# Which gate jobs of an input projection stand between the attention steps, and which behind the pooling jobs

## The chip, the cores and the metric

The kernel runs on one core of a Trainium2 chip. The metric is the device time of one launch in microseconds (us). Five engines work side by side, each with its own queue of instructions that it takes strictly in order: TensorE (PE; its weight loads stand in the trace as PEld), VectorE (DVE), ScalarE (ACT), GpSimd (POOL) and SyncE (SP, which here only issues transfers). They wait for one another through counters (semaphores) that an instruction raises when it ends.

## What is computed

One layer of a hybrid decoder for 256 prompt tokens and 8 sequences of 8 new tokens each (320 rows in all). Cut to the part that matters here:

```
z = x @ w_in + b_in                      # 320 x 4096: u | q | k | v | gate_pool | gate_attn
A = pool_mixer(u)                        # trailing means over 2/4/8/16 tokens, per-group map
a = softmax(q1 k1) - lambda*softmax(q2 k2)       # 4 heads; prompt, and 8 sequences with cached pages
B = RMSNorm_per_head(a @ v) * (1 - lambda_init)
merged = sigmoid(gate_pool) * (A @ w_pool_br) + sigmoid(gate_attn) * (B @ w_attn_br)
x1 = LN1(alpha*x + merged @ w_o)
x2 = LN2(alpha*x1 + HMoE(x1))            # 32 experts
x3 = LN3(alpha*x2 + sigmoid(x2 @ w_ple_gate + b) * (p @ w_ple))
```

## The kernel before

**The input projection as jobs.** The 4096 columns of `z` are cut into 32 jobs of 128 columns: 4 for u, 12 for q, k and v, 16 for the gates. A job `j` passes three engines. ACT's `high(j + 4)` (line 549) rounds 128 columns of weights into `w_high`, one of four buffers; DVE's `low(j)` (line 830) puts the rest, weight minus rounded weight, into `w_low`, also one of four; PE's `z_job(j)` (line 1355) makes 24 matmuls of 128 x 320 (8 depth slices by three products of high and low parts) into `bank[j % 2]`. PE waits for `wl_set >= j + 1`, so for `low(j)`, and for `z_out >= j - 1`, so for ACT having read the bank's former contents. ACT's own `z_job(j)` reads the bank: a plain bias add for q, k, v (line 567) and u (lines 573 and 574), a Sigmoid for a gate (line 578); then it does `high(j + 4)`. Weights come as 16 units of two jobs each, in the order `W_IN_ORDER`, into six slots of `ring`; a slot is loaded anew when the two `low`s that read it are done.

**The attention steps.** A loop over `i` from 0 to 13 is written out on PE, ACT and DVE. Steps 0 to 3 make the scores of one prompt head each; steps 4 to 11 those of one of the eight sequences each, and later parts of a sequence's work follow in later steps. A sequence step `i` on PE holds, in this order: `sample_scores(i - 4)` (lines 1423, 1424), `sample_values(i - 6)` (1449, 1452), `sample_fold(i - 5)` (1436, 1437), `keys(i - 3, 0)` (1409), the first half of a gate job (12 matmuls), `keys(i - 3, 1)` (1409 again), the second half of the job. `keys(s, n)` turns the cached key page `n` of sequence `s` into `bank[5]`. Page 0 is copied from there by ACT (line 619), page 1 by DVE (line 933), into `k_t`. There is one `bank[5]` and one `k_t`: `keys(s, 1)` waits for ACT's copy (`kt_a`), and the scores of the next step wait for both copies (`kt_a`, `kt_v`). POOL loads key and value pages, two sequences ahead (line 451). ACT's Exp of a sequence is line 613; DVE's work on the scores is lines 909 to 927; line 919 copies what `sample_fold` made, for `sample_values`.

**Behind the steps.** PE does the u jobs and, between them, turns the attention outputs (`turn_outputs`, line 1460). When DVE has put these into `oT`, POOL squares them (line 472). PE sums the squares (`ms`, line 1507, four heads), ACT takes the root (line 641), DVE the reciprocal (line 963), then the product `yaT` (line 967). POOL meanwhile, once the sums are made and u is out, adds the trailing windows (lines 485 to 492), DVE makes the differences `dT` (lines 975, 976), PE the per-group map (`yp`, line 1522). ACT rounds both branch inputs (`ya_high`, line 646, behind its last gate job; `yp_high`, line 650), DVE makes their low parts (`ya_low`, line 984; `yp_low`, line 987), and PE starts the branch matmuls (line 1536, 192 of them), which need all of these. The stages behind, output projection, layer norm, routing, 32 experts, each start from what the stage ahead gives.

In the kernel before, jobs 0 to 11 are q, k and v and stand ahead of the steps; gate jobs 12 to 23 stand in steps 0 to 11, one each; 24 to 27 are the u jobs; the gate jobs 28 to 31 stand behind `ms`, and PE's next work, the turning of the new u rows (line 1513), behind those.

## Time and profile before

| what | us |
|---|---|
| median of 3 runs | 644.64 (643.95 to 645.83) |
| span of the profiled execution, first to last instruction | 639.8 |
| PE busy | 547.1 (86%) |
| DVE busy | 294.9 (46%) |
| ACT busy | 213.7 (33%) |
| POOL busy | 62.1 (10%) |

The profiled execution has only its span; the median is 4.8 us longer, which is what lies around the first and the last instruction together with the spread from run to run. Of the chain of work that ended last PE holds 61%, DMA 14%, DVE 10%. Times in rows are microseconds from the start of the span. In the timeline rows the columns are start, duration, engine, line, operation, what is written and read, and in brackets the idle time of the engine ahead of the row and what ended it.

### The profile page before, as it was taken

The numbers are of one execution on the slowest core, as the hardware profiler recorded it, in microseconds if no ns is written. First come the engines' busy times: TensorE is split into PE (matmuls) and PEld (weight loads), VectorE is DVE, ScalarE is ACT, GpSimd is POOL, SyncE is SP. The second block draws the span as 40 slices with busy tenths as digits, with TensorE's granted clock in tenths as the row PEclk, the third lists the DMA queues.
The fourth block names the chain that finished last, engine by engine and source line by source line (L and its number), as shares of the span: only waits on it lengthen the run. The fifth ranks groups of instructions, "written<-read, shape, count | busy, mean of one in ns | idle before, by whom it ended". The sixth has DMA issues, their size and how long they took to land.

```text
span 639.8 us, 9483 instructions
## 1 busy us (share of the span) xinstructions
PE 547.1 (86%) x3616; PEld 394.1 (62%) x3616; DVE 294.9 (46%) x605; ACT 213.7 (33%) x372; POOL 62.1 (10%) x89
## 2 busy tenths in 40 slices
PE   3999789999969799399989797787796999679991
PEld 3999689889959787387545453333443544354770
DVE  3443866663799666784213222222121212148866
ACT  4344887773643511213111111111011131152333
POOL 2000013311643200300000000000000000000021
PEclk9999999999999899559989999999898899979996
DMA  8995257762436401960999999999999999930001
GB/s 293 361 305 174 72 160 219 243 208 83 148 132 216 133 0 57 365 235 26 363 364 365 367 368 368 368 367 365 364 366 368 377 366 364 362 120 0 2 33 49
DMA packets 108987, 151.86 MB, mean 237 GB/s; under 512 B 3088, under 2 KB 93397, under 8 KB 108816
## 3 DMA queue, kind: packets, MB, share of 16 engines
q1 hardware_dynamic: 104402, 137.72, 64.1%
q0 software_dynamic: 3728, 12.08, 5.9%
q10 hardware_dynamic: 822, 1.59, 0.7%
q8 instruction: 23, 0.38, 0.2%
q14 instruction: 12, 0.10, 0.0%
HBM read 148.59 MB, written 2.90 MB: 237 GB/s over the span
## 4 chain that ended last, share of the span: by engine, by line
PE 61%; DMA 14%; DVE 10%; issue 5%; SPq 4%; DVEq 3%; ACT 2%; POOL 0%; POOLq 0%; ACTq 0%
PE bank L1355 14%; DMA ring<-in_w_up_dram 13%; PE bank L1631 11%; PE bank L1334 9%; PE bank L1536 4%; PE bank L1740 3%; PE bank L1646 3%; SPq L405 3%; DVEq L1199 3%; PE bank L1596 2%; PE bank L1653 2%; PE bank L1313 1%; PE bank L1694 1%; DVE arena L963 1%; PE bank L1409 1%
## 5 line engine op out<-in xcount | busy, mean ns | idle before, releaser
L1631 PE MATMUL bank<-ring,arena 128*64 128x256 f32 x1024 | 131.0, 401 | 15.6 <-DMA ring<-in_w_up_dram 15.5
L1631 PEld LDWEIGHTS bank<-ring,arena 128*64 128x64 f32 x1024 | 75.3, 142 | 68.8 <-issue 40.4
L1175 DVE COPY arena<-bank 128x512 f32 x32 | 22.1, 692 | 162.7 <-PE bank L1653 162.7
L1355 PE MATMUL bank<-x_high,w_high 128*128 128x320 f32 x256 | 82.5, 322 | 2.7 <-DVE w_low L830 2.7
L1355 PE MATMUL bank<-x_low,w_high 128*128 128x320 f32 x256 | 80.2, 313 | 0.0
L1355 PE MATMUL bank<-x_high,w_low 128*128 128x320 f32 x256 | 80.0, 313 | 0.0
L1646 PE MATMUL bank<-ring,arena 128*64 128x512 f32 x256 | 62.9, 612 | 0.0
L830 DVE TENSOR_TENSOR w_low<-ring,w_high 128x1024 fp32r<-128x1024 f32 x32 | 39.9, 1253 | 32.2 <-ACT w_high L549 32.1
L1355 PEld LDWEIGHTS bank<-x_high,w_high 128*128 128x128 f32 x256 | 49.2, 192 | 3.3 <-issue 3.1
L1355 PEld LDWEIGHTS bank<-x_low,w_high 128*128 128x128 f32 x256 | 49.2, 192 | 0.1
L1355 PEld LDWEIGHTS bank<-x_high,w_low 128*128 128x128 f32 x256 | 49.0, 192 | 0.0
L728 ACT COPY arena<-bank 128x512 f32<-128x512 f32 x32 | 18.7, 586 | 71.6 <-PE bank L1646 71.6
L528 POOL TENSOR_TENSOR arena<-arena 128x512 f32<-128x512 f32 (+1 forms) x6 | 7.7, 1288 | 355.6 <-ACT arena L780 355.6
L724 ACT COPY arena<-bank 128x128 f32<-128x128 f32 x32 | 8.5, 265 | 82.6 <-PE bank L1639 82.6
L549 ACT CAST w_high<-ring 128x1024 fp32r<-128x1024 f32 x32 | 33.0, 1040 | 1.9 <-DMA ring<-in_w_in_dram 1.9
L1646 PEld LDWEIGHTS bank<-ring,arena 128*64 128x64 f32 x256 | 15.9, 139 | 24.8 <-issue 24.7
L1168 DVE TENSOR_TENSOR arena<-bank,arena 128x128 f32<-128x128 f32 x32 | 9.3, 292 | 44.0 <-issue 39.3
L719 ACT ACTIVATE arena<-bank 128x128 f32<-128x128 f32 x32 | 8.9, 277 | 59.7 <-PE bank L1631 59.7
L1639 PE MATMUL bank<-cst,arena 128*128 128x128 f32 x32 | 11.1, 345 | 17.3 <-DVE arena L1170 17.3
L1639 PEld LDWEIGHTS bank<-cst,arena 128*128 128x128 f32 x32 | 4.6, 144 | 31.7 <-DVE arena L1170 20.7
L1653 PEld LDWEIGHTS bank<-cst,arena 128*128 128x128 f32 x128 | 14.3, 147 | 14.8 <-issue 12.7
L1653 PE MATMUL bank<-cst,arena 128*128 128x128 f32 x128 | 22.4, 300 | 1.1 <-ACT arena L728 1.1
(284 smaller groups left out, 914.9 us busy)
## 6 DMA issues: line engine op xcount, KB each, us to landing
ring<-in_w_gate_dram SPq DMA_DIRECT2D x32, 1024.0 KB, 11.3
ring<-in_w_up_dram SPq DMA_DIRECT2D x32, 1024.0 KB, 13.5
ring<-in_w_down_dram SPq DMA_DIRECT2D x32, 1024.0 KB, 12.1
ring<-in_w_in_dram SPq DMA_DIRECT2D x16, 1024.0 KB, 9.8
arena<-in_cache_k_dram POOLq DMA_DIRECT2D x16, 256.0 KB, 4.1
arena<-in_cache_v_dram POOLq DMA_DIRECT2D x16, 256.0 KB, 3.4
ring<-in_w_o_dram SPq DMA_DIRECT2D x4, 1024.0 KB, 6.1
ring<-in_w_ple_gate_dram SPq DMA_DIRECT2D x4, 1024.0 KB, 12.6
```

The source lines that it names most:

```text
L405: sp.dma_start(unit(slot, k), src).then_inc(w_in_slot[slot], 16)
L549: nc.scalar.copy(w_high[:, j % 4], unit(slot_of(j // 2), KD)[:, :, P * (j % 2):P * (j % 2 + 1)]).then_inc(wh_set, 1)
L830: V.tensor_tensor(w_low[:, j % 4], unit(slot_of(j // 2), KD)[:, :, P * (j % 2):P * (j % 2 + 1)], w_high[:, j % 4].bitcast(F32), ALU.subtra ...
L1175: V.tensor_copy(YsT[:, :, bass.ds(place, WIN)].rearrange("p (d c) n -> p c d n", d=2), b[:, :].rearrange("p (c d n) -> p c d n", c=4, d=2) ...
L1199: return dve.value_load(start_i[0:1, 0, bass.ds(e, 1)], min_val=0, max_val=PAIRS)
L1334: last = mm(b[0:x.shape[1], 256 * q0:256 * q1].rearrange("p (s n) -> p s n", n=256), x, w[:, 2 * hf + q0:2 * hf + q1, k, :], start=(n == 0 ...
L1355: last = mm(bank[j % 2][:, 0:T], w[:, j % 4, k, :], x[:, k, :], start=(k == n == 0), stop=(k == KD - 1 and n == 2))
L1536: last = mm(bank[2 * w + n % 2][:, 0:T], wp[:, j % 4, 4 * w + k, :], yp_[:, k, :], start=(k == m == 0), stop=(k == 3 and m == 2))
L1631: last = mm(b[WIN * f:WIN * (f + 1), 0:256].rearrange("p (s n) -> p s n", s=2), x[:, WIN * k:WIN * (k + 1)], w[:, :, k, P * f:P * (f + 1)] ...
L1646: last = mm(bank[3][WIN * d:WIN * (d + 1), :], hT[:, WIN * f:WIN * (f + 1)], unit(slot, 2)[:, f, 512 * d:512 * (d + 1)], start=(f == 0), s ...
L1653: last = nc.tensor.transpose(b[:, P * c:P * (c + 1)], y_s[:, P * c:P * (c + 1)], ident)
L1740: last = mm(bank[6 + j % 2][p0:p0 + ROWS[t], :], Pj[:, n, P * t:P * t + ROWS[t]], Yj[:, n, 512 * hf:512 * (hf + 1)], start=(n == 0), stop= ...
```

## The change

Gate jobs 12 to 19 now stand in the attention steps: one whole job in each of steps 0 to 3, and half a job in each of steps 4 to 11, so that a job takes two steps. In steps 4 to 10 that half stands ahead of `keys(i - 3, 1)`, and nothing stands behind it in the step. Jobs 20 to 23 are u. Eight gate jobs, 24 to 31, come behind: 24 ahead of `ms`, 25 to 31 behind it. `W_IN_ORDER` brings the units of u two places earlier. ACT does its part of a job in the step where the job ends (5, 7, 9, 11), DVE's `low` likewise. Behind the steps DVE's `low(27)` now stands behind the second reciprocal, `low(28)` behind the fourth, `low(29)` behind `yaT`, `low(30)` and `low(31)` between the differences.

```diff
@@ -41,7 +41,7 @@
 RING = 12
 FRONT = 6
 
-W_IN_ORDER = [2, 3, 4, 5, 6, 7, 8, 9, 10, 11, 12, 13, 0, 1, 14, 15]
+W_IN_ORDER = [2, 3, 4, 5, 6, 7, 8, 9, 10, 11, 0, 1, 12, 13, 14, 15]
 U_BRANCH = 16
 U_WO = 20
 U_EXPERT = 24
@@ -51,6 +51,20 @@
 U_GATE = U_LATE + 12
 
 Z_JOBS = 32
+FIRST_GATE, FIRST_U, LATE_GATE = 12, 20, 24
+
+
+def z_parts(i):
+
+    if i < 4:
+        return [(FIRST_GATE + i, 0), (FIRST_GATE + i, 1)]
+    if i < 12:
+        return [(FIRST_GATE + 4 + (i - 4) // 2, i % 2)]
+    return []
+
+
+def z_ended(i):
+    return [j for j, half in z_parts(i) if half == 1]
 
 
 def slot_of(i):
...
@@ -628,18 +642,18 @@
                     n = i // 2 - 2
                     act.wait_ge(pv_ps, 2 * n + 2)
                     nc.scalar.copy(oT[:, 2 * n:2 * n + 2, 0:PROMPT], bank[6 + n][:, :].rearrange("p (h q) -> p h q", h=2)).then_inc(op_out, 1)
-                if i < 12:
-                    z_job(12 + i)
+                for j in z_ended(i):
+                    z_job(j)
             act.wait_ge(spv_ps, SEQS)
             nc.scalar.copy(os_raw[:, 1, :], bank[7][:, :]).then_inc(or_set, 1)
-            for j in range(24, 28):
+            for j in range(FIRST_U, LATE_GATE + 1):
                 z_job(j)
 
             act.wait_ge(ms_ps, 4)
             act.wait_ge(spv_ps, SEQS)
             for h in range(H):
                 nc.scalar.activation(rs[:, h, :], bank[2 + h][:, 0:T], ACT.Sqrt, bias=eps[:, :], scale=1.0 / P).then_inc(std_set, 1)
-            for j in range(28, 32):
+            for j in range(LATE_GATE + 1, Z_JOBS):
                 z_job(j)
 
             act.wait_ge(ya_set, 1)
@@ -883,7 +897,8 @@
                             last = V.tensor_reduce(mx[:, b, 2 * c + q:2 * c + q + 1], s_p[:, 2 * b + c, 128 * q:128 + 256 * q], AX.X, ALU.max)
                     link(last)
                     V.tensor_scalar(nmx[:, b, :], mx[:, b, :], -1.0, None, ALU.mult).then_inc(sc_max, 1)
-                    low(15 + i)
+                    for j in z_ended(i):
+                        low(j + 3)
 
                     dve.wait_ge(sc_exp, i + 1)
                     link(V.reciprocal(rr[:, b, :], sm[:, b, :]))
@@ -936,7 +951,8 @@
                         dve.wait_ge(v_ps, t + 1)
                         V.tensor_copy(v_tm[0:ROWS[t], t, :], bank[5 + t][0:ROWS[t], :]).then_inc(v_out, 1)
                 if i >= 4:
-                    low(15 + i)
+                    for j in z_ended(i):
+                        low(j + 3)
             def sample_outputs(n):
 
                 dve.wait_ge(ot_ps, n + 1)
@@ -950,10 +966,11 @@
             for g in range(GROUPS):
                 last = V.tensor_copy(lvS[0][:, g, :, 0:15], bank[5][:, 120 * g:120 * (g + 1)].rearrange("p (s j) -> p s j", s=SEQS))
             last.then_inc(st_set, 1)
+            low(FIRST_U + 3)
             sample_outputs(1)
-            for j in range(29, Z_JOBS):
+            for j in range(LATE_GATE, LATE_GATE + 3):
                 low(j)
-            dve.wait_ge(z_out, 28)
+            dve.wait_ge(z_out, LATE_GATE)
             for g in range(GROUPS):
                 last = V.tensor_copy(u_new[:, g, :].rearrange("p (s j) -> p s j", s=SEQS), lvS[0][:, g, :, 15:23])
             last.then_inc(unew_set, 1)
@@ -961,11 +978,13 @@
             for h in range(H):
                 dve.wait_ge(std_set, h + 1)
                 last = V.reciprocal(rs[:, h, :], rs[:, h, :])
+                if h % 2 == 1:
+                    low(LATE_GATE + 3 + h // 2)
             link(last)
             dve.wait_ge(os_out, 2 * H)
             dve.wait_ge(op_out, 2)
             V.scalar_tensor_tensor(yaT[:], oT[:], gs[:, :], rs[:], ALU.mult, ALU.mult).then_inc(ya_set, 1)
-            low(Z_JOBS)
+            low(LATE_GATE + 5)
 
             dve.wait_ge(ko_set, TILES)
             dve.wait_ge(stored, 64)
@@ -975,6 +994,9 @@
                 V.scalar_tensor_tensor(dT[:, g, 0:PROMPT], lvP[lev][:, g, 15:271], 1.0 / 2 ** (g + 1), lvP[0][:, g, 15:271], ALU.mult, ALU.subtract)
                 V.scalar_tensor_tensor(dT[:, g, PROMPT:T].rearrange("p (s j) -> p s j", s=SEQS), lvS[lev][:, g, :, 15:23],
                                        1.0 / 2 ** (g + 1), lvS[0][:, g, :, 15:23], ALU.mult, ALU.subtract).then_inc(d_set, 1)
+                if g < 2:
+                    low(LATE_GATE + 6 + g)
+            low(Z_JOBS)
 
             for n, r in ((0, 15), (1, 64)):
                 dve.wait_ge(u_ps, n + 1)
@@ -1343,17 +1365,22 @@
             nc.tensor.transpose(bank[6][:, 0:41], vec[:, :], ident[0:41, 0:41]).then_inc(vec_ps, 1)
             pe.wait_ge(xl_set, 6)
 
-            def z_job(j, halfway=None):
-
-                pe.wait_ge(wl_set, j + 1)
-                if j >= 2:
-                    pe.wait_ge(z_out, j - 1)
-                for k in range(KD):
-                    if k == KD // 2 and halfway:
-                        halfway()
+            def z_part(j, half):
+
+                if half == 0:
+                    pe.wait_ge(wl_set, j + 1)
+                    if j >= 2:
+                        pe.wait_ge(z_out, j - 1)
+                for k in range(KD // 2 * half, KD // 2 * (half + 1)):
                     for n, (w, x) in enumerate(((w_high, x_high), (w_high, x_low), (w_low, x_high))):
                         last = mm(bank[j % 2][:, 0:T], w[:, j % 4, k, :], x[:, k, :], start=(k == n == 0), stop=(k == KD - 1 and n == 2))
-                last.then_inc(z_ps, 1)
+                if half == 1:
+                    last.then_inc(z_ps, 1)
+
+            def z_job(j):
+
+                z_part(j, 0)
+                z_part(j, 1)
 
             z_job(0)
             pe.wait_ge(col_set, 2)
@@ -1476,8 +1503,12 @@
                     sample_fold(i - 5)
                 if 3 <= i < 11:
                     keys(i - 3, 0)
-                if i < 12:
-                    z_job(12 + i, (lambda: keys(i - 3, 1)) if 3 <= i < 11 else None)
+                for n, (j, half) in enumerate(z_parts(i)):
+                    if i == 3 and n == 1:
+                        keys(0, 1)
+                    z_part(j, half)
+                if 4 <= i < 11:
+                    keys(i - 3, 1)
                 if i == 0:
                     pe.wait_ge(z_out, 12)
                     for t in range(TILES):
@@ -1494,9 +1525,9 @@
             for g in range(GROUPS):
                 last = nc.tensor.transpose(bank[5][:, 120 * g:120 * (g + 1)], state[0:120, P * g:P * (g + 1)], ident[0:120, 0:120])
             last.then_inc(st_ps, 1)
-            z_job(24)
+            z_job(FIRST_U)
             turn_outputs(1)
-            for j in range(25, 28):
+            for j in range(FIRST_U + 1, LATE_GATE + 1):
                 z_job(j)
             pe.wait_ge(sq_set, 1)
             pe.wait_ge(st_set, 1)
@@ -1505,7 +1536,7 @@
             pe.wait_ge(kt_v, SEQS)
             for h in range(H):
                 mm(bank[2 + h][:, 0:T], ones[:, :], sq[:, h, :], start=True, stop=True).then_inc(ms_ps, 1)
-            for j in range(28, Z_JOBS):
+            for j in range(LATE_GATE + 1, Z_JOBS):
                 z_job(j)
             pe.wait_ge(std_set, H)
             pe.wait_ge(unew_set, 1)
```

On PE, sequence step 6 (before) and 6 (changed): L1355 and L1376 are matmuls of a gate job, L1409 and L1436 the turning of a key page, L1423 and L1450 the scores of a sequence. Before:

```order
L1355 MATMUL bank<-x_low,w_high 128x320
L1355 MATMUL bank<-x_high,w_low 128x320
L1409 MATMUL bank<-cst,arena 128x128 x4
L1355 MATMUL bank<-x_high,w_high 128x320
L1355 MATMUL bank<-x_low,w_high 128x320
L1355 MATMUL bank<-x_high,w_low 128x320
```

And in the changed kernel:

```order
L1376 MATMUL bank<-x_low,w_high 128x320
L1376 MATMUL bank<-x_high,w_low 128x320
L1436 MATMUL bank<-cst,arena 128x128 x4
L1450 MATMUL bank<-arena 32x256
L1451 MATMUL bank<-arena 32x64
L1450 MATMUL bank<-arena 32x256
```

The twelve matmuls behind the second key page are gone; the scores, which read the copies of both key pages, now stand directly behind its turning.

On DVE, from the last three `low`s behind the outputs (L830, L844) over the copies of u (L958, L975), the reciprocals (L963, L980) and `yaT` (L967, L986) to the differences (L975 and L976; L994 and L995). Before:

```order
L830 TENSOR_TENSOR w_low<-ring,w_high 128x1024 x3
L958 COPY arena<-arena 128x64 x4
L963 RECIPROCAL arena<-arena 128x320 x4
L967 SCALAR_TENSOR_TENSOR arena<-arena,small 128x1280
L837 TENSOR_TENSOR w_low<-ring,w_high 128x512 x2
L975 SCALAR_TENSOR_TENSOR arena<-arena 128x256
L976 SCALAR_TENSOR_TENSOR arena<-arena 128x64
```

And in the changed kernel:

```order
L844 TENSOR_TENSOR w_low<-ring,w_high 128x1024 x3
L975 COPY arena<-arena 128x64 x4
L980 RECIPROCAL arena<-arena 128x320 x2
L844 TENSOR_TENSOR w_low<-ring,w_high 128x1024
L980 RECIPROCAL arena<-arena 128x320 x2
L844 TENSOR_TENSOR w_low<-ring,w_high 128x1024
L986 SCALAR_TENSOR_TENSOR arena<-arena,small 128x1280
L844 TENSOR_TENSOR w_low<-ring,w_high 128x1024
L994 SCALAR_TENSOR_TENSOR arena<-arena 128x256
L995 SCALAR_TENSOR_TENSOR arena<-arena 128x64
L844 TENSOR_TENSOR w_low<-ring,w_high 128x1024
L994 SCALAR_TENSOR_TENSOR arena<-arena 128x256
```

Before, no `low` of a gate job stands between the first reciprocal and the last difference; now there are five, two of them among the reciprocals.

On ACT, from the end of the u jobs to the roots (L641, L655): L578 and L592 are the Sigmoid of a gate job, L549 and L563 the rounding of weights. Before:

```order
L573 ACTIVATE arena<-bank,col 128x256
L574 ACTIVATE arena<-bank,col 128x8x8
L549 CAST w_high<-ring 128x1024
L641 ACT_TABLE_LOAD
L641 ACTIVATE arena<-bank,small 128x320 x4
L578 ACT_TABLE_LOAD
L578 ACTIVATE arena<-bank,col 128x320
L559 CAST w_high<-ring 128x512 x2
```

And in the changed kernel:

```order
L587 ACTIVATE arena<-bank,col 128x256
L588 ACTIVATE arena<-bank,col 128x8x8
L563 CAST w_high<-ring 128x1024
L592 ACTIVATE arena<-bank,col 128x320
L563 CAST w_high<-ring 128x1024
L655 ACT_TABLE_LOAD
L655 ACTIVATE arena<-bank,small 128x320 x4
L592 ACT_TABLE_LOAD
L592 ACTIVATE arena<-bank,col 128x320
L563 CAST w_high<-ring 128x1024
```

One gate job now stands ahead of the roots, and seven, not four, between them and the rounding of `yaT` (L646 and L660).

## Rows read from the trace of the kernel before

**Rows 1.** Table of stretches, of all engines: start and end, busy time (instructions), clock

```profile
core 0: us, PE busy (x) PEld busy (x) DVE busy (x) ACT busy (x) POOL busy (x), PEclk, DMA share, GB/s
104.34:111.17 6.83, 6.83 (x80) 6.02 (x79) 4.05 (x12) 5.64 (x8) 2.71 (x6) 1.00 0.76 216
163.00:180.30 17.30, 17.28 (x114) 16.28 (x112) 15.41 (x11) 11.48 (x20) 10.96 (x19) 1.00 0.32 105
180.30:188.00 7.70, 2.50 (x9) 1.58 (x10) 7.70 (x18) 3.96 (x7) 4.34 (x7) 1.00 0.34 110
```

**Rows 2.** Timeline of TensorE's weight loads, a sequence step with its start and the next

```profile
104.34 0.18 PEld L1423 LDWEIGHTS bank<-arena 128*32 128x32 f32 x8 [0.19 <-issue]
...
108.74 0.50 PEld L1409 LDWEIGHTS bank<-cst,arena 128*128 128x128 f32 x4
109.21 0.19 PEld L1355 LDWEIGHTS bank<-x_high,w_high 128*128 128x128 f32 x1
...
111.17 0.18 PEld L1423 LDWEIGHTS bank<-arena 128*32 128x32 f32 x8 [0.19 <-issue]
```

**Rows 3.** Chain of work that ended last: start, duration, engine, line; three jobs

```profile
152.61 10.58 PE bank L1355 x72
```

**Rows 4.** Timeline of ScalarE and VectorE in the same step

```profile
107.23 0.56 ACT L613 ACTIVATE arena<-arena,small 128x320 f32<-128x320 f32 x1
...
109.52 0.69 DVE L933 COPY arena<-bank 128x512 f32<-128x512 f32 x1 [0.82 <-PE bank L1409]
110.12 1.22 DVE L830 TENSOR_TENSOR w_low<-ring,w_high 128x1024 fp32r<-128x1024 f32 x1
```

**Rows 5.** Timeline of VectorE and TensorE, step 13: a wait for a copy

```profile
146.42 0.17 DVE L920 COPY arena<-bank 64x32 f32<-64x32 f32 x1
...
146.64 0.38 PEld L1449 LDWEIGHTS bank<-arena 128*32 128x32 f32 x16 [0.52 <-DVE arena L920]
```

**Rows 6.** Timeline of VectorE and TensorE, step 4 and the start of step 5

```profile
95.99 0.69 DVE L933 COPY arena<-bank 128x512 f32<-128x512 f32 x1 [0.40 <-PE bank L1409]
...
97.41 0.33 PEld L1396 LDWEIGHTS bank<-arena 128*128 128x128 f32 x2
...
98.31 0.18 PEld L1423 LDWEIGHTS bank<-arena 128*32 128x32 f32 x8
```

**Rows 7.** Page loads of line 451: one issue of keys, and all landings

```profile
111.82 0.54 POOL L451 DMA_DIRECT2D arena<-in_cache_k_dram  x1 [0.59 <-issue]
...
DMA to landing us min/median/max: 2.8/3.9/7.8
```

**Rows 8.** Timeline of TensorE: sums of squares, u rows, first branch matmul

```profile
163.01 2.31 PE L1507 MATMUL bank<-arena,ones 128*128 128x320 f32 x8
...
179.24 0.60 PE L1513 MATMUL bank<-cst,arena 128*15 128x128 f32 x4
...
187.89 0.38 PE L1536 MATMUL bank<-yp_high,w_high 128*128 128x320 f32 x1 [3.40 <-issue]
```

**Rows 9.** Timeline of VectorE behind the steps

```profile
166.10 4.00 DVE L958 COPY arena<-arena 128x64 f32<-128x64 f32 x1
...
170.51 8.18 DVE L963 RECIPROCAL arena<-arena 128x320 f32<-128x320 f32 x4
...
184.48 1.47 DVE L984 TENSOR_TENSOR ya_low<-arena,ya_high 128x1280 fp32r<-128x1280 f32 x1
185.88 1.91 DVE L987 SCALAR_TENSOR_TENSOR yp_low<-bank,col,yp_high 128x320 fp32r<-128x320 f32 x4
```

**Rows 10.** Timeline of ScalarE behind the steps: roots, rounding of yaT

```profile
166.13 1.78 ACT L641 ACTIVATE arena<-bank,small 128x320 f32<-128x320 f32 x4
...
180.90 1.26 ACT L646 CAST ya_high<-arena 128x1280 fp32r<-128x1280 f32 x1
```

**Rows 11.** VectorE and GpSimd at the same time

```profile
157.82 2.28 DVE L830 TENSOR_TENSOR w_low<-ring,w_high 128x1024 fp32r<-128x1024 f32 x1 [1.20 <-ACT w_high L549]
...
166.74 2.00 POOL L485 TENSOR_TENSOR arena<-arena 128x1080 f32<-128x1080 f32 x1
```

More of the change, by code:

```diff
@@ L479, in _ @@
             pool.dma_start(w_grp[:], a["w_pool_grp"].rearrange("l g c e -> c (l g) e")).then_inc(wgrp_here, 16)
-            pool.wait_ge(z_out, 28)
+            pool.wait_ge(z_out, LATE_GATE)
             pool.wait_ge(st_set, 1)
@@ L564, in z_job @@
                 b = bank[j % 2]
-                if j < 12:
+                if j < FIRST_GATE:
                     dst = (qT, kT, vT)[j // 4][:, j % 4, :]
                     nc.scalar.activation(dst, b[:, 0:T], ACT.Identity, bias=col[:, 4 + j:5 + j]).then_inc(z_out, 1)
-                elif 24 <= j < 28:
-                    g = j - 24
+                elif FIRST_U <= j < LATE_GATE:
+                    g = j - FIRST_U
                     if g == 0:
@@ L576, in z_job @@
                 else:
-                    g = j - 12 if j < 24 else j - 16
+                    g = j - FIRST_GATE if j < FIRST_U else j - 16
                     nc.scalar.activation(gT[:, g, :], b[:, 0:T], ACT.Sigmoid, bias=col[:, 16 + g:17 + g]).then_inc(z_out, 1)
```

## The prediction

> **What bounds the kernel now.** I read the chain of waits first (which engine holds the time), then the table of stretches (is that engine full there), then the timelines of one attention step and of the part behind the steps.
>
> In the attention steps TensorE is the bound. In step 6 it is busy for 6.83 of 6.83 us, at a granted clock of 1.00, that is the upper level of 2.4 GHz; VectorE has 4.05 us of work in the same stretch and ScalarE 5.64 [rows 1]. The next scores begin 6.83 us behind these [rows 2]. Behind the u jobs TensorE is full as well, from the sums of squares to the u rows (17.28 of 17.30 us); then comes the one place where it idles, 2.50 us of work in 7.70 [rows 1], until the first branch matmul at 187.89 [rows 8]. So the idle time that a reordering could fill is 5.2 us in all, between 180.3 and 187.9. Everything behind 187.89 waits for the branch matmuls, and none of its work is touched: I carry a shift of that moment to the end one to one. No other price is needed then; the work added is nothing, since jobs, casts and `low`s keep their number and size.
>
> **Part 1: four jobs leave the steps.** Three jobs in a row take 10.58 us for 72 matmuls [rows 3]: 0.147 us each, 1.76 for half a job, 3.53 for one. Eight steps lose half a job each, 14.1 us of TensorE.
>
> That half was a cover. Before, the second key page is turned at 108.74, TensorE goes on at 109.21 with the second half of the job [rows 2], and VectorE copies the page out from 109.52, for 0.69 us [rows 4], beside it. In the changed kernel the scores stand directly behind the turning and need that copy. A wait of TensorE for a copy of VectorE ends 0.05 us behind it (146.59 to 146.64) [rows 5]. So the scores of step 7 would begin at 109.52 + 0.69 + 0.05 = 110.26, 5.92 us behind those of step 6, and not 5.07: a step gains 0.91, not 1.76, and TensorE waits 0.85 us.
>
> Is anything else then later than that copy? ScalarE's Exp begins at 107.23 here [rows 4], 2.9 us into the step, because it first rounds weights for a job; with a Sigmoid in every second step only it comes no later, and its copy of page 0 follows it. VectorE's `low`, 1.22 us [rows 4], stays behind the copy in steps 5, 7, 9 and 11 and delays only the next softmax, by some 0.2 us, which TensorE reads a step later. I take 0.
>
> Step by step: steps 5 to 10 gain 0.91 each, 5.5 us. In step 4 the values of the last prompt head (97.41 to 98.31) stand between the turning and the scores. They come 1.76 earlier and would end at 96.55; the copy ends at 95.99 + 0.69 + 0.05 = 96.73 [rows 6]. The gain is 1.58. Step 11 turns no keys and gains its whole 1.76. Sum: 8.8 us of 14.1. The bounds for the wait: the copy alone, 0.69, gives 9.8; the 0.2 us of the late softmax added gives 7.6.
>
> **Part 2: four more jobs behind.** All of it counts from the sums of squares, at 163.01 before [rows 8]. One job, 24, now stands ahead of them: they begin at 163.01 - 8.8 + 3.53 = 157.75. From them to the u rows TensorE had 16.23 us (163.01 to 179.24), four jobs of 14.1 and 2.1 for the sums. Job 25 begins at 159.85, job 27 could at 166.9.
>
> Now VectorE. The roots began 3.12 us behind the sums (166.13 against 163.01), and four take 1.78 [rows 10]: the first is ready at 157.75 + 3.12 + 0.44 = 161.3. Before, the reciprocals did not begin with it but at 170.51, because a copy of the new u rows hung for 4.00 us [rows 9], while GpSimd added windows (from 166.74) [rows 11]. Now these copies come when the last u job is done, at 157.75 - 3.53 = 154.2, ahead of the windows, so the reciprocals begin at 161.3. Four take 8.18 us [rows 9], 2.05 each: two end at 165.4, `low(27)` (1.22) at 166.6, in time for job 27 at 166.9. The other two end at 170.7, `low(28)` at 171.9 at the earliest. TensorE has ended job 27 at 170.4 and needs `low(28)`: it waits 1.5 us. That is new; before, no `low` stood among the reciprocals.
>
> What a `low` costs beside GpSimd is open. GpSimd's windows begin 3.73 us behind the start of the sums [rows 8, 11], so at 161.5, with 10.96 us of GpSimd work in the old stretch [rows 1]: both `low`s fall into it. One `low` beside GpSimd took 2.28 us instead of 1.22 [rows 4, 11], 1.06 more; the copy named hung for 4.00. I take the `low`'s own row, once, for `low(28)`: a wait of 2.5 us. The bounds are 1.5, and 5.3 if `low(27)` hangs like the copy (3.8 more in all, when the windows are over).
>
> The Trainium skill ("SBUF — State Buffer", section on the two separate sides) says that VectorE with two SBUF inputs and GpSimd exclude each other on one port pair, and that the one that comes first holds it for its whole instruction. By that a `low` would wait for one GpSimd instruction, 2.00 us at most here [rows 11], and the sum's upper end would be 3.5, not 5.3; the copy's 4.00 us is longer than any one of them, so I keep the row.
>
> With 2.5 the u rows begin at 159.85 + 7 x 3.53 + 2.5 = 187.05, 7.8 later than before.
>
> **Part 3: from the u rows to the branch.** Before, 8.65 us (179.24 to 187.89), in which VectorE's late chain was the cause. Now the reciprocals end at 171.7, `low(28)` at 172.9; VectorE's rows from there to `ya_low` took 5.8 us (178.69 to 184.48) [rows 9], and with `low(29)` to `low(31)`, 3.7 more, they are done by 182.4, ahead of the last job's end; `low(29)` has the 3.53 us of job 28 as its cover. What is last is ScalarE, which rounds `yaT` only behind the last Sigmoid and its weights: that ended 2.92 us behind the last job (180.90 + 1.26 against 179.24) [rows 8, 10]. Then VectorE's `ya_low`, 1.40 to the next row, and the four `yp_low`, 1.91 [rows 9], and 0.1 to TensorE as before (187.79 to 187.89): 6.35 us. The per-group map (2.4 us at most, the busy time of the stretch) [rows 1] and its rounding lie beside this. The gain is 2.3.
>
> **The sum.** +14.1 - 8.8 + 2.5 - 2.3 = +5.5 us at the first branch matmul. The profiled execution would have a span of 645.3, and the median 644.64 + 5.5 = 650.2, with the same 4.8 us around it. Put otherwise: 5.3 us of new waits in the steps and 2.5 behind them are bought with 2.3 of the old 5.2.
>
> **Rivals.**
> *The copy stays hidden (not slower).* If TensorE could go from the turning to the scores without the wait, because the copy's end falls on the scores' start, the steps would gain all of 14.1 us: +2.5 - 2.3, 644.8; with `low(28)` not held up by GpSimd 643.8, and with no wait for `low(28)` at all 642.3. For it: TensorE idles nowhere in a step before, so no wait there has been seen to cost. Against: queues are in order, and a wait of this kind was paid in full [rows 5]. It decides at a wait of 0.25 us a step, where the sum falls under +2; the copy's bare 0.69 us stands against that.
>
> *The `low`s are held up longer.* `low(27)` hangs like the u copy: 5.3 instead of 2.5, 653.0. For it: it becomes ready at 165.4, in the middle of the windows. Against: GpSimd waits between its groups, and a `low` has so far lost 1.06 only.
>
> *Pages come late.* A second key page is issued at 111.82, for a turning two steps later, at about 120.2 (108.74, less 1.76 and 0.4 for the first page, plus two steps): 8.4 us, which shrink by two gains of 0.91 to 6.6. Landings take 2.8 to 7.8, half of them under 3.9 [rows 7]. Against: the ring's weights, which slow them, are asked for half as often in the steps. If two pages are 1 us late, 652.
>
> *The added jobs hide fully (same).* If neither `low` makes TensorE wait, +14.1 - 8.8 - 2.3 = +3.0, 647.6: still slower.
>
> **How the numbers follow.** The forecast, copies exposed and `low(28)` late by 1.5 to 3.5 us: 0.62. Later `low`s 0.12, late pages 0.06, no wait for the `low`s 0.09, the copy hidden 0.08, something that turns it into a gain 0.03. The likeliest time is 650.2. The range runs from the best wait in the steps (9.8 for 8.8) with the best `low` (1.5): 648.2, stretched to 647.6 for the case without `low` waits, to 653.0 for the late `low`s. What is left out is the hidden copy and the sums of two bad cases, under 0.2. A measurement can tell about 0.3% from no change, 1.9 us here: faster than 642.7 only if the copy is hidden and no `low` waits, 0.04; within, 0.09; slower, 0.87.
>
> **What would show it.** In the changed profile the sequence steps should begin 5.9 us apart, with an idle time of some 0.8 us of TensorE ahead of the scores, ended by VectorE's page copy; steps of 5.1 would be the hidden copy, of over 6.2 another cause (pages or ScalarE). The sums of squares should begin near 157.8. TensorE should wait 1.5 to 3.5 us ahead of job 28, ended by `w_low`, with four reciprocals directly ahead of that `low` on VectorE. The u rows should begin near 187, the branch near 193.4, 6.4 behind them. The prediction is wrong if the branch starts before 190, or if a later stage gives the shift back.

## The result and the profile after

The changed kernel takes 649.43 us (median of 4 runs, 648.30 to 650.61), the kernel before 644.30 beside it (4 runs, 641.29 to 645.83): ratio 1.0089, with an interval of 1.0056 to 1.0121. It is slower by 5.1 us; forecast were 5.5 and 650.2.

The profiled execution of the changed kernel took 648.30 us with a span of 646.6, against a span of 639.8 before. The clearest view is TensorE's waits from 60 to 200 us: engine, line, who released it, total, times, longest.

```profile
PE bank L1450 <- issue: 5.0, 6, 0.8
...
PE bank L1567 <- issue: 3.2, 1, 3.2
PE bank L1436 <- ACT arena L633: 1.7, 2, 1.5
PE bank L1476 <- DMA arena<-in_cache_v_dram: 1.2, 1, 1.2
PE bank L1376 <- DVE w_low L844: 1.1, 1, 1.1
```

Three are new: six waits of 0.8 us ahead of the scores (L1450), one for a value page (L1476), one for `low(28)` (L1376). L1567 is the first branch matmul, the old idle time of [rows 8]; L1436 held the same time before, and so did the one left out, in step 2. The label "issue" on L1450 names nobody; the timelines of TensorE's weight loads and of VectorE's copy do (start, duration, engine, line, operation, and in brackets the idle time ahead):

```profile
103.17 0.21 PEld L1450 LDWEIGHTS bank<-arena 128*32 128x32 f32 x8 [1.04 <-issue]
...
107.60 0.50 PEld L1436 LDWEIGHTS bank<-cst,arena 128*128 128x128 f32 x4
109.14 0.21 PEld L1450 LDWEIGHTS bank<-arena 128*32 128x32 f32 x8 [1.04 <-issue]
```

```profile
108.38 0.69 DVE L948 COPY arena<-bank 128x512 f32<-128x512 f32 x1 [1.47 <-PE bank L1436]
```

This is step 6, to be held against [rows 2, 4]. The second key page is turned from 107.60, VectorE copies it from 108.38 to 109.07, the scores begin at 109.14. Before, twelve matmuls stood in that time. The steps follow each other at 5.97 us, not 6.82.

The table of stretches answers [rows 1]: step 6, the stretch from the sums to the u rows, and the one up to the branch (start and end, then busy time and instructions by engine, TensorE's granted clock, DMA share, GB/s).

```profile
103.17:109.14 5.97, 5.14 (x66) 4.38 (x66) 3.89 (x11) 3.91 (x6) 2.69 (x5) 1.00 0.89 253
161.67:190.00 28.33, 27.19 (x180) 26.22 (x179) 19.52 (x20) 14.86 (x23) 16.11 (x19) 1.00 0.38 121
190.00:196.25 6.25, 3.07 (x18) 2.09 (x15) 4.71 (x8) 4.39 (x8) 4.67 (x7) 1.00 0.49 166
```

TensorE idles 0.83 us in a step that had none before, 1.14 us between sums and u rows, and 3.18 us, not 5.20, ahead of the branch. The four landmarks of the stretch behind the steps, in TensorE's timeline (before: [rows 8]):

```profile
161.67 2.31 PE L1538 MATMUL bank<-arena,ones 128*128 128x320 f32 x8
175.69 0.41 PE L1376 MATMUL bank<-x_high,w_high 128*128 128x320 f32 x1 [1.14 <-DVE w_low L844]
189.87 0.60 PE L1544 MATMUL bank<-cst,arena 128*15 128x128 f32 x4
196.25 0.38 PE L1567 MATMUL bank<-yp_high,w_high 128*128 128x320 f32 x1 [3.18 <-issue]
```

One number has to be known for what follows. An execution's end scatters by more than the effects here: the same kernel before took 642.06 and 646.72 us in two executions on one chip, with a mean granted clock of 0.939 and 0.932. Over all profiles the time from the first branch matmul to the end of the span lies between 448.5 and 454.7 us, with no order by kernel. So I measure, besides medians, the time in the trace from the first weight load of the first sequence's scores to that of the first branch matmul (the other columns, too, count from weight load to weight load); it holds everything that the change touches. Three kernels were profiled twice, and their two executions agree there within about 0.3 us, unless the clock fell in it. All times in us:

| kernel | step spacing, late steps | scores to sums | sums to u rows | u rows to branch | scores to branch | median, ratio to before |
|---|---|---|---|---|---|---|
| before | 6.82 | 70.92 | 16.23 | 8.76 | 95.91 | 644.30 |
| changed | 5.97 | 68.39 | 28.20 | 6.48 | 103.07 | 649.43, 1.0089 |
| copy_alone | 7.73 | 76.20 | 16.23 | 8.76 | 101.19 | 648.66, 1.0064 |
| quarters | 5.53 and 5.11 by turns | 64.55 | 28.21 | 6.48 | 99.24 | 646.71, 1.0036 |
| scores_late | 5.65 | 64.72 | 28.20 | 6.49 | 99.41 | 647.81, 1.0060 |
| u_in_steps | 5.97 | 65.95 | 28.20 | 6.49 | 100.64 | 648.34, 1.0054 |
| lows_ahead | 5.97 | 66.72 | 26.79 | 6.49 | 100.00 | 647.58, 1.0035 |
| ya_early | 5.97 | 66.98 | 28.20 | 5.00 | 100.18 | 646.58, 1.0041 |
| quarters_all | 5.53 and 5.11 by turns | 64.03 | 26.79 | 5.00 | 95.82 | 640.89, 0.9951 |

Each of the seven kernels below the changed one was timed in 11 or 12 runs; before, beside them, had a median of 644.01 (35 runs, with copy_alone, scores_late, u_in_steps and lows_ahead) and 643.59 (28 runs, with the other three). The intervals of the five kernels with one repair overlap with that of the changed kernel (1.0056 to 1.0121), so what a single repair is worth rests on the stretch, and that on one execution of each.

### The profile page after: what moved, and what is told of

It is laid out like the page before. It is cut to its first block, busy times and chain, and to the rows that moved or that the text cites. A ratio compares the mean times of both kernels' runs of the same rounds, so it can differ in the third digit from the quotient of the medians.

```text
span 646.6 us, 9475 instructions
## 1 busy us (share of the span) xinstructions
PE 547.4 (85%) x3616; PEld 394.8 (61%) x3616; DVE 292.6 (45%) x605; ACT 203.6 (31%) x364; POOL 67.2 (10%) x89
## 4 chain that ended last, share of the span: by engine, by line
PE 64%; DMA 12%; DVE 10%; issue 5%; DVEq 4%; ACT 2%; SPq 1%; POOL 0%; POOLq 0%; ACTq 0%
PE bank L1376 15%; PE bank L1662 13%; DMA ring<-in_w_up_dram 10%; PE bank L1356 8%; PE bank L1677 4%; PE bank L1567 4%; DVEq L1221 4%; PE bank L1771 3%; PE bank L1627 2%; PE bank L1684 2%; PE bank L1335 2%; PE bank L1725 1%; PE bank L1436 1%; DVE arena L980 1%; PE bank L1670 1%
## 5 line engine op out<-in xcount | busy, mean ns | idle before, releaser
L1376 PE MATMUL bank<-x_high,w_high 128*128 128x320 f32 x256 | 82.7, 323 | 3.8 <-DVE w_low L844 3.8
L1376 PE MATMUL bank<-x_low,w_high 128*128 128x320 f32 x256 | 80.8, 315 | 0.0
L1376 PE MATMUL bank<-x_high,w_low 128*128 128x320 f32 x256 | 80.6, 315 | 0.0
L844 DVE TENSOR_TENSOR w_low<-ring,w_high 128x1024 fp32r<-128x1024 f32 x32 | 40.7, 1277 | 26.9 <-ACT w_high L563 26.9
L1376 PEld LDWEIGHTS bank<-x_high,w_high 128*128 128x128 f32 x256 | 49.8, 195 | 4.7 <-issue 3.1
L1376 PEld LDWEIGHTS bank<-x_low,w_high 128*128 128x128 f32 x256 | 49.7, 194 | 0.1
L1376 PEld LDWEIGHTS bank<-x_high,w_low 128*128 128x128 f32 x256 | 49.5, 193 | 0.0
L563 ACT CAST w_high<-ring 128x1024 fp32r<-128x1024 f32 x32 | 33.0, 1041 | 0.6 <-DMA ring<-in_w_in_dram 0.6
L1684 PE MATMUL bank<-cst,arena 128*128 128x128 f32 x128 | 21.9, 296 | 1.1 <-ACT arena L742 1.1
```

The source lines that it names most:

```text
L563: nc.scalar.copy(w_high[:, j % 4], unit(slot_of(j // 2), KD)[:, :, P * (j % 2):P * (j % 2 + 1)]).then_inc(wh_set, 1)
L844: V.tensor_tensor(w_low[:, j % 4], unit(slot_of(j // 2), KD)[:, :, P * (j % 2):P * (j % 2 + 1)], w_high[:, j % 4].bitcast(F32), ALU.subtra ...
L1376: last = mm(bank[j % 2][:, 0:T], w[:, j % 4, k, :], x[:, k, :], start=(k == n == 0), stop=(k == KD - 1 and n == 2))
L1684: last = nc.tensor.transpose(b[:, P * c:P * (c + 1)], y_s[:, P * c:P * (c + 1)], ident)
```

## Experiments

The theory to be tested: two waits, the copy of the second key page and `low(28)`, cost more than the shorter idle time ahead of the branch gives back. The rivals: that the 0.8 us ahead of the scores are not the copy but something else that the profile calls "issue", such as TensorE's own change from turning to scores; and that page loads or the stages behind the branch make the difference.

### The copy's cover taken away alone

copy_alone is the kernel before, with all its twelve jobs in the steps; only the second key page is turned behind the whole job and no longer in its middle.

```diff
-                    z_job(12 + i, (lambda: keys(i - 3, 1)) if 3 <= i < 11 else None)
+                    z_job(12 + i, (lambda: keys(i - 3, 1)) if i == 3 else None)
+                if 4 <= i < 11:
+                    keys(i - 3, 1)
```

> The kernel before with one edit: in sequence steps 4 to 10 the second key page is turned behind the whole gate job, not between its halves; twelve gate jobs still stand in the steps. Theory of the exposed copy: TensorE then waits for VectorE's page copy at each step's end, 0.83 us in six steps (step 4 is covered by the values of the last prompt head), the steps go from 6.82 to about 7.65 us, and since the stages behind count from there, the time goes from 644.3 to about 649.3. Rival: the 0.83 us that the changed kernel shows ahead of the scores and that the trace puts down to issue is TensorE's own switch to another kind of matmul, which is paid in the kernel before as well: steps stay at 6.82, time 644.3.

The stretch grew by 5.28 us, the median by 4.65; ratio 1.0064, interval 1.0043 to 1.0085. TensorE's waits:

```profile
PE bank L1423 <- issue: 5.0, 6, 0.8
PE bank L1396 <- DVE arena L902: 4.4, 2, 3.4
```

The same 5.0 us in six parts appear ahead of the scores (here L1423), without any job having moved behind the steps. The second wait of 1.0 of the prompt values (L1396) is no part of it: it stands in step 3, ahead of the edited steps and of the stretch. In the profile of before the granted clock was 0.50 from 77.1 to 80.3 us, behind the first such wait; here it was 1.00 there, and TensorE came to the next one earlier. This place in the program alone costs about what the whole change lost. It doesn't yet part the copy from a change of TensorE's work: both stand directly ahead of the scores here.

### Cover for the copy in two ways

scores_late puts the values and the fold of earlier sequences between the turning of the second page and the scores. The fold is a matmul that turns what it reads, like the keys, so by the rival (TensorE's own change from turning to scores) the wait would stay; by the theory it goes, since the copy has got its time.

```diff
-                if 4 <= i < 12:
-                    sample_scores(i - 4)
                 if 6 <= i:
                     sample_values(i - 6)
                 if 5 <= i < 13:
                     sample_fold(i - 5)
+                if 4 <= i < 12:
+                    sample_scores(i - 4)
```

VectorE's copies of the fold move ahead of its work on the scores in the same way.

> The changed kernel, with the scores of a sequence moved behind the values and the fold of the earlier sequences, on TensorE; VectorE takes the fold's copies ahead of the scores. The work is the same. Theory of the exposed copy: values and fold (1.6 us) now cover the page copy; a sequence step goes from 5.97 to 5.2, or to 5.4 where ScalarE's copy of the first page, behind its Exp, comes 0.2 late: 3.4 to 4.6 us less than the changed kernel, about 645.3. Rival (switch on TensorE): steps stay at 5.97, time 649.4. A third way: the softmax of a sequence begins 1.6 us later in the step and its chain becomes the bound; steps near 6, with waits for ScalarE or VectorE at the fold.

quarters keeps the order of the changed kernel and turns the second page in the middle of the half job, six matmuls ahead of it and six behind.

```diff
                 for k in range(KD // 2 * half, KD // 2 * (half + 1)):
+                    if between and k == KD // 2 * half + KD // 4:
+                        between()
...
-                    z_part(j, half)
-                if 4 <= i < 11:
-                    keys(i - 3, 1)
+                    z_part(j, half, (lambda: keys(i - 3, 1)) if 4 <= i < 11 else None)
```

> The changed kernel with one edit: in steps 4 to 10 the second key page is turned in the middle of the half job, six matmuls ahead of it and six (0.88 us) behind it, and not behind all twelve. Theory of the exposed copy: six matmuls cover the 0.83 us of the page copy, and the six ahead still cover ScalarE's copy of the first page; steps go from 5.97 to about 5.15 and the branch begins some 5 us earlier than in the changed kernel: 644.4, as before the change. Rival: ScalarE's copy of the first page, behind its Exp, is late for the earlier turning and the wait only moves there: steps near 5.7, 648. A second rival: key pages land too late for steps of 5.15 and TensorE waits for transfers in some of them: 646.

In both the wait named "issue" ahead of the scores is gone. What TensorE waits for instead, first in scores_late and then in quarters:

```profile
PE bank L1436 <- ACT arena L633: 2.9, 7, 1.5
PE bank L1436 <- DMA arena<-in_cache_k_dram: 1.2, 1, 1.2
```

```profile
PE bank L1438 <- ACT arena L633: 3.6, 6, 1.5
...
PE bank L1438 <- DMA arena<-in_cache_k_dram: 0.5, 1, 0.5
```

So the cause was the copy. But the steps of scores_late fell to 5.65 us, not to the 5.2 or 5.4 expected, and those of quarters to 5.53 and, every second one, to the 5.1 that a fully covered copy allows. The next late thing is ScalarE's copy of page 0, which the turning of page 1 waits for, as both go through `bank[5]`. Its timeline in step 6 of quarters, ScalarE and then TensorE:

```profile
103.27 0.53 ACT L592 ACTIVATE arena<-bank,col 128x320 f32<-128x320 f32 x1 [0.33 <-PE bank L1378]
103.70 1.04 ACT L563 CAST w_high<-ring 128x1024 fp32r<-128x1024 f32 x1
104.75 1.28 ACT L627 ACT_TABLE_LOAD   x1
106.05 0.56 ACT L627 ACTIVATE arena<-arena,small 128x320 f32<-128x320 f32 x1
...
106.61 0.57 ACT L633 COPY arena<-bank 128x512 f32<-128x512 f32 x1
```

```profile
107.22 0.42 PEld L1438 LDWEIGHTS bank<-cst,arena 128*128 128x128 f32 x4 [0.49 <-ACT arena L633]
```

The job ended at the end of step 5, so in step 6 ScalarE's queue holds its Sigmoid, the rounding, a table load and the Exp ahead of the copy, which ends at 107.18. It is so in every second step (6, 8 and 10); in step 9, with no Sigmoid ahead, TensorE did not wait. In scores_late the copy is late in almost every step, since the Exp ahead of it waits for scores that now come later: the third way of that expectation, in part. Covering VectorE's copy is worth 3.8 us of the stretch (103.07 to 99.24), 2.3 if the 1.5 us of clock are taken out (below); not the 5.0 that the waits add up to, because 1.9 come back as waits for ScalarE's copy (3.6, not 1.7) and 0.5 as one for a key page. These were the two rivals in quarters' expectation, and both were right in part.

### The u job's halves into the last two steps

Steps 12 and 13 have no job, in the kernel before as in the changed one. u_in_steps gives them the two halves of the first u job.

```diff
+                if i >= 12:
+                    z_part(FIRST_U, i - 12)
...
-            z_job(FIRST_U)
             turn_outputs(1)
```

> The changed kernel, with the first u job cut in two halves that stand in steps 12 and 13, and not behind them. Theory: in the changed kernel the last two value pages come 1.15 us late for step 13 since steps 12 and 13 hold no job, and that idle time lets the clock fall to its lower level for 3.4 us; the halves cover the page wait, the wait for the fold's copy (0.4) and, if the clock follows the idle time, 1.5 us of slow matmuls: 1.5 to 3 us less, 646.4 to 647.9. Rival: the pages are late because the transfer queue is full, and TensorE waits as long at the same place: 649.4.

The wait for the value page (1.2 us) is gone, and with it the drop of the clock at this place (in this execution it came behind the wait ahead of the branch instead, at 193.7); the stretch is 2.43 shorter than in the changed kernel, the median with 648.34 within its noise. The prediction had not priced this place. What it holds in the changed kernel: GpSimd's issue of the last value pages, and TensorE's timeline.

```profile
135.94 0.54 POOL L465 DMA_DIRECT2D arena<-in_cache_v_dram  x1 [4.30 <-issue]
137.07 0.54 POOL L465 DMA_DIRECT2D arena<-in_cache_v_dram  x1 [0.60 <-issue]
```

```profile
140.32 1.08 PE L1476 MATMUL bank<-arena 128*32 128x128 f32 x16 [1.15 <-DMA arena<-in_cache_v_dram]
```

GpSimd can issue the last pages only when the values two sequences earlier have been read, in step 11. TensorE would have used the last one at 139.17, 2.1 us behind its issue; it landed 3.1 us behind it, no slower than the quicker half of [rows 7], and TensorE gets it 1.15 us late. So it was not a full transfer queue, the rival of the expectation. Nor is it that steps 12 and 13 hold no job, as the expectation has it, for they held none before; what is gone is half a job in step 11, 1.76 us between the reading of the buffer and its next use. Before, the last value page took 3.4 us and still came in time: TensorE waited there for the fold's copy alone [rows 5]. Then the matmuls take 1.08 us instead of the 0.64 of step 12. The table of stretches around the wait shows why:

```profile
137.00:139.20 2.20, 2.17 (x34) 1.43 (x32) 0.89 (x1) 1.71 (x3) 0.54 (x1) 1.00 0.75 184
139.20:140.30 1.10, 0.00 (x0) 0.01 (x1) 0.31 (x2) 0.00 (x0) 0.00 (x0) 0.96 0.27 108
140.30:142.80 2.50, 2.48 (x28) 1.73 (x29) 0.00 (x0) 0.59 (x1) 0.00 (x0) 0.50 0.00 0
```

TensorE was busy at 1.00, then idle for 1.1 us, and behind that it ran at 0.50, the lower level of 1.2 GHz.

### `low(27)` and `low(28)` ahead of the reciprocals

```diff
+            for n in range(3, 5):
+                low(LATE_GATE + n)
             for h in range(H):
                 dve.wait_ge(std_set, h + 1)
                 last = V.reciprocal(rs[:, h, :], rs[:, h, :])
-                if h % 2 == 1:
-                    low(LATE_GATE + 3 + h // 2)
```

> The changed kernel, with the low parts of jobs 27 and 28 made ahead of the four reciprocals on VectorE, where it has been idle for 5.6 us, and not among them. Theory: the wait of 1.14 us ahead of job 28 goes, the reciprocals begin when they did, and all behind comes 1.1 us earlier: 648.3. Rival: the last chain on VectorE from the reciprocals to the first branch matmul sets the branch's start and not TensorE's jobs: 649.4 or more.

The time from sums to u rows fell by 1.41 us, from 28.20 to 26.79, and the wait for `w_low` is gone; u rows to branch stayed at 6.49. That is 0.3 more than the wait of the rows, which leave two things out: a job's last matmul has 0.31 us there, though in a running job the next starts 0.15 behind it, and the first matmul behind the wait takes 0.41. So the wait was the `low`'s place behind four reciprocals, and `yaT`, which waits for the reciprocals, is not what holds the branch. The median is 647.58, 1.0035 (1.0008 to 1.0062).

### ScalarE's rounding of `yaT` ahead of its last three jobs

```diff
-            for j in range(LATE_GATE + 1, Z_JOBS):
+            for j in range(LATE_GATE + 1, LATE_GATE + 5):
                 z_job(j)
...
             nc.scalar.copy(ya_high[:], yaT[:]).then_inc(y_high, 1)
+            for j in range(LATE_GATE + 5, Z_JOBS):
+                z_job(j)
```

VectorE makes `ya_low` ahead of its copies of the u rows, with a wait for the last job, since `ya_low` lies in memory that the jobs read until then.

> The changed kernel; ScalarE rounds yaT ahead of its last three gate jobs, and VectorE makes ya_low as soon as the last job has ended, ahead of the copies of the u rows. Theory of part 3 of the prediction: the 6.38 us from the u rows to the branch are ScalarE's last job, its rounding of yaT, then VectorE's two low parts; with the first rounding and ya_low off that chain it takes about 4.8, 1.5 us less, 647.9. Rival: the per-group map and its rounding set the branch as well, 5.9 at best: 648.9.

The time from u rows to branch is 5.00, not 6.48. ScalarE's `ya_high` stands at 178.47 here and not behind the last job:

```profile
178.47 1.27 ACT L660 CAST ya_high<-arena 128x1280 fp32r<-128x1280 f32 x1
```

### All together

quarters_all takes quarters, the halves of the u job in steps 12 and 13, the `low`s ahead and the early rounding, with the edits as above.

> The changed kernel with four edits together: the second key page in the middle of the half job, the halves of the first u job in steps 12 and 13, the low parts of jobs 27 and 28 ahead of the reciprocals, the early rounding of yaT. Theory: the gains add, 5 + 1.5 + 1.4 + 1.5 us at the branch: 640.0, 4 us faster than before the change. Rival: with TensorE's waits gone, transfers of pages or ScalarE become the bound of the steps and half of the gain is lost: 644.

640.89 us, ratio 0.9951 (0.9924 to 0.9977): faster than before by 2.7 us, and than the changed kernel, timed at another time, by 8.5. The repairs work together as they did alone: steps of 5.53 and 5.11, sums to u rows 26.79, u rows to branch 5.00, no wait for value pages. What is left:

```profile
PE bank L1441 <- ACT arena L633: 3.6, 6, 1.5
...
PE bank L1571 <- issue: 1.7, 1, 1.7
PE bank L1441 <- DMA arena<-in_cache_k_dram: 0.9, 1, 0.9
```

Its stretch is 95.82 against 95.91 before, so the profile does not show the 2.7 us of the medians. It is 7.3 us shorter than that of the changed kernel, where the expectation added up 9.4 (its 5 for the steps did not come); that the median fell near the 640.0 expected is in part luck. To see whether one of the two first profiles was out of line, three kernels were profiled again.

> The kernel before, a second profiled execution. Open is why quarters_all is 2.7 us faster by medians although its profile needs as long from the first sample scores to the first branch matmul (95.82 us) as the first profile of before (95.91). If that first execution was a quick one in this stretch, the second should need more here, 97 to 99 us. If the stretch varies by less than 0.3 us between executions (95.6 to 96.2), the 2.7 us lie outside it.

> The changed kernel, a second profiled execution. If the 3.4 us at the lower granted clock in step 13 came in the first execution only, the stretch from the first scores to the first branch matmul takes 103.07 - 1.7 = 101.4 us here; if the step's idle time always brings them, 103.1 again. The steps' spacing of 5.97, the wait for low(28) of 1.1 and the 6.48 from the u rows to the branch should come again in either case.

> quarters_all, a second profiled execution: its stretch from the first scores to the first branch matmul took 95.82 us. The step of 6.08 us held a wait of 0.9 for a key page. If such late pages come in some executions only, 94.9 to 95.8 here; if they always come, 95.8 again.

Before again took 96.11, quarters_all again 95.51: the stretch explains 0.1 to 0.6 us. Of the rest the runs tell this much: the mean granted clock of quarters_all's timed runs was 0.9390, that of the runs of before beside them 0.9351. Among the timed runs of before, a run's time falls by 2 to 3 us for each 0.01 of clock (straight lines through the 35 and the 28 runs), so I estimate that some 1 us goes with the clock. Whether the stages behind the branch or chance hold the rest, and why the clock is higher, no run shows, and I leave it open.

The changed kernel again took 101.69, with the same steps (5.97), the same wait for `low(28)` (1.1) and the same 6.48 at the end. Step 13 ran without the drop, although TensorE idled for 0.96 us there, and a key page was late by 0.3:

```profile
140.10 0.64 PE L1476 MATMUL bank<-arena 128*32 128x128 f32 x16 [0.96 <-DMA arena<-in_cache_v_dram]
```

So the late value page belongs to the kernel, and the drop at this place to one execution: 103.07 less 101.69, with 0.3 for the key page and less 0.2 for the shorter value wait, is 1.5 us.

## Why the prediction was right, point by point

**What bounds.** Right. TensorE was full in the steps, so a wait put there shows in full.

**Part 1, steps.** Forecast was a step of 5.92 and a wait of 0.85; measured 5.97 and 0.83. From the first scores to the values of step 12, 52.50 us became 44.24: a gain of 8.26 where 8.8 were forecast. copy_alone and quarters show that it was the copy. The rival that the copy stays hidden falls. Of the doubts taken at zero, ScalarE's copy of page 0 was indeed not late, but only because VectorE's was later: with that covered it cost 0.4 us in every second step.

**Steps 12 and 13.** This term was missing. From the values of step 12 to the sums, 18.4 us plus one job, 3.5, should have stayed 21.9; they took 24.15. Of the 2.2 more, 1.15 are the value page and 1.5 the clock in that execution; the fold's wait of 0.4 [rows 5] is gone. The rival of late pages had the mechanism and a price of 2 us for two pages, but looked at keys alone. The values of the last sequence have the shorter way: from the reading of their buffer in step 11 to its next use in step 13 there is now half a job, not a whole one, and step 12 has none.

**Part 2, `low(28)`.** Mis-sized. Forecast 2.5, bounds 1.5 to 5.3; measured 1.14, below both. The order of VectorE behind the steps (start, duration; before: [rows 9]):

```profile
165.20 4.16 DVE L980 RECIPROCAL arena<-arena 128x320 f32<-128x320 f32 x2 [5.63 <-ACT arena L655]
169.28 1.16 DVE L844 TENSOR_TENSOR w_low<-ring,w_high 128x1024 fp32r<-128x1024 f32 x1
170.36 4.15 DVE L980 RECIPROCAL arena<-arena 128x320 f32<-128x320 f32 x2
174.43 1.20 DVE L844 TENSOR_TENSOR w_low<-ring,w_high 128x1024 fp32r<-128x1024 f32 x1
```

The reciprocals take 2.08 each, as forecast, and the roots come 2.97 behind the sums, for 3.12. The step that failed is the added 1.06 for a `low` beside GpSimd. Both `low`s ran in their plain time, 1.16 and 1.20 us, in the middle of GpSimd's windows. The 1.06 was read from a `low` that began at 157.82 [rows 11], when GpSimd's squares had been running for 1.1 us (before):

```profile
156.71 2.31 POOL L472 TENSOR_TENSOR arena<-arena 128x1280 f32<-128x1280 f32 x1 [13.79 <-DVE arena L944]
```

It was the price of coming second, and not of any `low` beside GpSimd (last section). Without it the forecast was 1.5; in time the wait cost 1.41 (lows_ahead). `low(27)` made nobody wait, and the copies of u, as forecast, no longer hang (four in 0.50 us, from 159.07).

**Part 3.** Forecast 6.35, measured 6.38 in these rows; ya_early shows that ScalarE's rounding behind its last Sigmoid was last, as said. Two slips in this part moved nothing: its terms add up to 6.33, and it has the reciprocals end at 171.7, where part 2 gives 170.7.

**The sum.** Forecast was +5.5 at the branch. The stretch of the first profile says +7.2 and that of the second +5.8 (101.69 against 95.91); the medians +5.1. That the median fits to 0.8 us has some luck in it: the missing value page (+1.15) and the smaller gain in the steps (+0.5) were offset by a `low(28)` that cost 1.1 less (sums to u rows 28.20, forecast 29.3) and by the fold's wait that fell away (0.4). The clock's 1.5 came on top in one execution, and the prediction had no term for it. The span was forecast at 645.3 and came at 646.6; the 4.8 us between span and median were no constant: 1.7 lie around a span (648.30 less 646.6), and the rest was the distance of one execution from the median.

**Behind the branch.** The shift is carried on: from the first branch matmul to the end 451.9 us before and 450.4 after, both within the scatter named above.

## What to carry to other kernels

An operation between two dependent ones may be worth more as a cover than as work: before moving it, look at what another engine does while it runs, and leave as much of it in place as that engine's latency needs (here 0.88 us, six matmuls of a half job of twelve, were enough for a copy of 0.69). When the cover is restored, look for what is next late, which here was the other engine's copy out of the same buffer, 0.4 us in every second step. And a loop's last passes, which have no work of their own to cover with, live on the cover of the passes ahead and need a term of their own in the sum: the last page load cost 1.15 us that the steady steps did not show.

## What the runs showed of the hardware

**Who waits when VectorE and GpSimd meet.** Behind the sums of the changed kernel it was mostly GpSimd. Its timeline, with additions (L501) and products (L506) beside different work of VectorE, and below them the same two additions before, beside a reciprocal:

```profile
173.31 0.21 POOL L506 TENSOR_TENSOR arena<-arena,cst 128x16 f32<-128x16 f32 x1
...
174.51 3.02 POOL L501 TENSOR_TENSOR arena<-arena 128x128 f32<-128x128 f32 x2
177.61 1.08 POOL L506 TENSOR_TENSOR arena<-arena,cst 128x16 f32<-128x16 f32 x1
```

```profile
174.83 0.79 POOL L487 TENSOR_TENSOR arena<-arena 128x128 f32<-128x128 f32 x2
```

At 173.31 VectorE was in a reciprocal: 0.21 us. At 174.51 it had begun `low(28)`, and `yaT` followed: 3.02 us for the two additions, until behind the end of `yaT` (177.26), so GpSimd lost twice in a row. At 177.61 it was in `low(29)`: 1.08 us, until just behind that `low`'s end (178.61). VectorE's rows of `yaT` and `low(29)`:

```profile
175.56 1.70 DVE L986 SCALAR_TENSOR_TENSOR arena<-arena,small 128x1280 f32<-128x1280 f32 x1
177.18 1.43 DVE L844 TENSOR_TENSOR w_low<-ring,w_high 128x1024 fp32r<-128x1024 f32 x1
```

The reverse stands in the same trace: GpSimd's squares began first, and the `low` ended 1.09 us behind their end (150.67), near its plain duration:

```profile
148.36 2.31 POOL L486 TENSOR_TENSOR arena<-arena 128x1280 f32<-128x1280 f32 x1 [10.75 <-DVE arena L960]
```

```profile
149.00 2.76 DVE L844 TENSOR_TENSOR w_low<-ring,w_high 128x1024 fp32r<-128x1024 f32 x1 [0.73 <-ACT w_high L563]
```

The Trainium skill ("SBUF — State Buffer", section "Who interferes with whom") says that a VectorE instruction with two inputs in SBUF contends with a GpSimd instruction that reads SBUF, that one with at most one such input, outside of the two-port modes, does not, and that whoever issues first has the shared pair for its whole instruction. These rows of the `low`s and of the reciprocals agree with each part of that. The row of the copy that hung for 4.00 us before is not explained by one such hold: it is longer than any one instruction of GpSimd there, and the copy began 0.64 us ahead of the addition [rows 9, 11].

**The clock.** An idle time of 1.15 us of TensorE in step 13 was followed by 2.5 us at 0.50 in one execution. In four others, of the same kernel and of quarters, lows_ahead and ya_early, idle times of 0.96 to 1.14 us at the same place were not. In the second execution of the changed kernel the lower level came at the branch instead (table of stretches, the granted clock the third number from the right):

```profile
194.60:197.60 3.00, 3.00 (x11) 3.00 (x12) 2.27 (x4) 0.00 (x0) 1.24 (x2) 0.50 0.90 285
```

What decides between them the runs do not show; a microsecond of idle time can cost 1.5 more behind it. Comparing kernels a few microseconds apart therefore needs many executions, or a stretch of the trace in which the clock is seen to be the same.
